# Stage seams of a three-layer network: the branch scale copied last, column sums by transposes, expert rows fetched by index

**Profiler page.** How to read it: one execution, slowest core, us unless ns; L and a number is a source line. 1 busy time by engine, 2 the same in 40 slices (tenths; PEclk the granted TensorE clock), 3 DMA queues, 4 the chain that set the end, 5 groups by cost and what they waited for, 6 DMA issues and landing times.

```text
span 2340.3 us, 30207 instructions
## 1 busy us (share of the span) xinstructions
PE 2199.9 (94%) x11951; PEld 1858.5 (79%) x11951; DVE 1741.2 (74%) x1716; ACT 1317.2 (56%) x1394; POOL 93.5 (4%) x133
## 2 busy tenths in 40 slices
PE   6999999889999999999888899999999999999995
PEld 5977797779878685998786688888888787878784
DVE  6567686557754764676768698888888888898896
ACT  4654356445434423443553476767776767777773
POOL 2000000000010010001000000000000000000000
PEclk8999989989989998999898899999999999999998
DMA  9745663337876412667555399999999999999994
GB/s 327 249 177 197 231 218 113 145 143 253 291 246 218 145 40 100 238 239 281 198 186 198 139 380 338 373 346 378 338 372 347 376 357 366 363 350 372 347 374 179
DMA packets 245325, 615.99 MB, mean 263 GB/s; under 512 B 10826, under 2 KB 19381, under 8 KB 245173
## 3 DMA queue, kind: packets, MB, share of 16 engines
q1 hardware_dynamic: 226756, 530.27, 61.7%
q0 software_dynamic: 15712, 77.66, 9.4%
q10 hardware_dynamic: 2770, 6.83, 0.7%
HBM read 607.40 MB, written 11.53 MB: 264 GB/s over the span
## 4 chain that ended last, share of the span: by engine, by line
PE 70%; DVE 13%; DMA 9%; ACT 6%; issue 3%; POOL 0%; ACTq 0%; DVEq 0%; POOLq 0%; SPq 0%
PE ps L1462 17%; PE ps L695 15%; PE ps L1467 9%; PE ps L737 8%; PE ps L718 5%; DMA ring<-in_moe_w_up 4%; ACT w_high L2148 3%; DVE w_low L3118 3%; DVE ada L2190 3%; PE ps L781 2%; DMA ring<-in_moe_w_gate 2%; DVE ring_low L2181 2%; PE ps L1438 1%; DVE arena L2181 1%; DMA slab<-in_w_ada 1%
## 5 line engine op out<-in xcount | busy, mean ns | idle before, releaser
L3118 DVE TENSOR_TENSOR w_low<-ring,w_high 128x2048 fp32r<-128x2048 f32 x336 | 764.2, 2291 | 124.0 <-ACT w_high L2148 82.1
L2148 ACT CAST w_high<-ring 128x2048 fp32r<-128x2048 f32 x336 | 638.2, 1912 | 242.9 <-DMA ring<-in_moe_w_up 70.3
L1507 ACT CAST part_high<-ring 128x1024 fp32r<-128x1024 f32 x287 | 297.3, 1049 | 357.4 <-PE ps L737 150.3
L2181 DVE TENSOR_TENSOR ring_low<-ring,part_high 128x1024 fp32r<-128x1024 f32 x287 | 340.6, 1217 | 190.0 <-ACT part_high L1507 188.5
L1462 PE MATMUL ps<-w_high,tokens_hl 128*128 128x512 f32 x1792 | 448.7, 392 | 2.8 <-ACT w_high L2148 2.7
L1462 PEld LDWEIGHTS ps<-w_high,tokens_hl 128*128 128x128 f32 x1792 | 332.7, 188 | 73.8 <-ACT w_high L2148 5.8
L737 PE MATMUL ps<-part_high,arena_split 128*128 128x512 f32 x752 | 244.6, 407 | 14.0 <-DVE arena_split L2181 6.1
L1467 PE MATMUL ps<-w_low,tokens_hl 128*128 128x512 f32 x896 | 243.4, 393 | 2.8 <-DVE w_low L3118 2.7
L1462 PE MATMUL ps<-w_high,hidden_hl 128*128 128x512 f32 x896 | 224.5, 392 | 0.0
L1467 PEld LDWEIGHTS ps<-w_low,tokens_hl 128*128 128x128 f32 x896 | 165.6, 188 | 46.6 <-DVE w_low L3118 13.2
L1462 PEld LDWEIGHTS ps<-w_high,hidden_hl 128*128 128x128 f32 x896 | 166.4, 188 | 34.3
(11 more groups left out here) (277 smaller groups left out, 2270.5 us busy)
## 6 DMA issues: line engine op xcount, KB each, us to landing
ring<-in_moe_w_gate SPq DMA_DIRECT2D x56, 2048.0 KB, 8.8
ring<-in_moe_w_up SPq DMA_DIRECT2D x56, 2048.0 KB, 9.7
ring<-in_moe_w_down SPq DMA_DIRECT2D x56, 2048.0 KB, 9.6
slab<-in_ada_w POOLq DMA_DIRECT2D x64, 768.0 KB, 5.5
ring<-in_w_in SPq DMA_DIRECT2D x22, 2048.0 KB, 8.7
ring<-in_w_ff SPq DMA_DIRECT2D x16, 2048.0 KB, 8.7
ring<-in_cd_w_in SPq DMA_DIRECT2D x7, 2048.0 KB, 8.7
slab<-in_w_ada POOLq DMA_DIRECT2D x16, 768.0 KB, 5.2
```

The costliest lines, as they stand in the source:

```text
L1507: L(nc.scalar.copy(o, i), s)
L2148: nc.scalar.copy(high, whole).then_inc(sem("high_ready"), 1)
L2181: L(V.tensor_tensor(o, a, b, op), s)
L3118: V.tensor_tensor(low, whole, high.bitcast(F32), ALU.subtract).then_inc(sem("low_ready"), 1)
```

**Old kernel.**

| what | value |
|---|---|
| median of three runs | 2343.03 us |
| the profiled execution | 2342.23 us, span 2340.3 us |
| TensorE busy | 2199.9 us (94%) |
| VectorE busy | 1741.2 us (74%) |
| ScalarE busy | 1317.2 us (56%) |
| GpSimd busy | 93.5 us (4%) |
| read from and written to HBM | 264 GB/s over the span |

**Reference program.**

```python
for l in range(DEPTH_2):                       # one layer of another kind runs ahead of these two
    sh1, sc1, g1, sh2, sc2, g2 = jnp.split(cond @ ada_w[l] + ada_b[l], 6, axis=-1)
    hn = rmsnorm(x, norm_mix_w[l]) * (1.0 + sc1[:, None]) + sh1[:, None]
    ...
    x = x + g1[:, None] * mix
    hn = rmsnorm(x, norm_ffn_w[l]) * (1.0 + sc2[:, None]) + sh2[:, None]
    ...                                        # swiglu, or moe_swiglu in the last layer
    x = x + g2[:, None] * ffn

def moe_swiglu(h, router_w, router_b, wg, wu, wd):
    ...
    for e in range(N_EXPERTS):
        out = out + gates[..., e:e + 1] * swiglu(h, wg[e], wu[e], wd[e])
    return out
```

**Modification.** At each seam ScalarE evacuates its odd tiles of the first tokens as soon as the roots are out, then those of the second, splits each pair as it comes, and copies the branch scale last; VectorE evacuates the even tiles of the first tokens ahead of scaling the second. The waits of TensorE for the branch scale move to where its banks are written again. For units 1, 2, 4 and 5 the column sums become sixteen transposes on TensorE and a reduction over the free axis on VectorE; at units 2 and 4 the branch scale's product moves behind the first part of the chunk, and VectorE takes the shift ahead of the stage's last feeds. At the seam into ff1 two of the four parts of the first chunk are fed behind the residual. In the expert rounds the normed tokens are written to HBM once; TensorE turns the selection into token numbers by two products with one column, GpSimd fetches the 128 rows by index, and TensorE transposes them. The first round's slots are filled as before.

```diff
+            n_rounds = pool.value_load(rounds[0:1, 0:1], min_val=EXPERTS, max_val=ROUNDS)
+            slot_token = rounds[:, 2 + 2 * TT:3 + 2 * TT].bitcast(mybir.dt.uint32)
+            pool.wait_ge(sem("slot_tokens"), 1)
+            with pool.Fori(0, n_rounds) as i:
+                pool.indirect_dma_start(A(XN, D), None, token_rows, bass.IndirectOffsetOnAxis(ap=slot_token, axis=0)
+                                        ).then_inc(sem("tokens_fetched"), 16)
+                pool.wait_ge(sem("slot_tokens"), i + 2)
...
-                    pe.wait_ge(sem("gain_out"), u)
...
-                        if unit in SUMS_AT:
-                            pe.wait_ge(*{2: (sem("ff_relu"), 16), 4: (sem("sw_product"), 11)}[unit])
-                        modulation_columns(unit)
-                        if unit in SUMS_AT:
-                            modulation_gain()
+                        pe.wait_ge(*{1: (sem("y_low"), 8), 2: (sem("ff_relu"), 16), 4: (sem("sw_product"), 11),
+                                     5: (sem("cd_out1"), 14)}[unit])
+                        turn_modulation(unit)
...
+                            if unit and SUMS_AT.get(unit) == c and q == plan.parts_of[plan.stage[name][0] + c][0]:
+                                pe.wait_ge(sem("mod_taken"), unit + 2)
+                                modulation_gain()
...
-            def modulation_columns(u):
+            def turn_modulation(u):
                 pe.wait_ge(sem("ada_ready"), u + 3)
                 for j in range(2 * KT):
-                    mm = pe.matmul(ps[:, 1 if u in SUMS_AT else 3, j:j + 1], ada[:, j * P:(j + 1) * P], ones[:, 0:1],
+                    mm = pe.transpose(ps[:, j // 4, (j % 4) * P:(j % 4 + 1) * P], ada[:, j * P:(j + 1) * P], ident)
+                mm.then_inc(sem("mod_summed"), 1)
+
+            def modulation_columns(u):
+
+                pe.wait_ge(sem("ada_ready"), u + 3)
+                for j in range(2 * KT):
+                    mm = pe.matmul(ps[:, 3, j:j + 1], ada[:, j * P:(j + 1) * P], ones[:, 0:1],
                                    start=True, stop=True)
                 mm.then_inc(sem("mod_summed"), 1)
...
+            def number_tokens():
+
+                for t in range(TT):
+                    mm = pe.matmul(ps[:, 4, 0:1], select[:, t, :], con("token_number")[:, t:t + 1], start=(t == 0),
+                                   stop=(t == TT - 1))
+                mm.then_inc(sem("routed"), 1)
+
+            def turn_fetched():
+
+                for k in range(KT):
+                    mm = pe.transpose(ps[:, k // 4, (k % 4) * P:(k % 4 + 1) * P], xn[:, 0, k * P:(k + 1) * P], ident)
+                mm.then_inc(sem("gathered"), 1)
...
+                    if f == 2:
+                        pe.wait_ge(sem("expert_out"), i * 2 + 2)
+                        pe.wait_ge(sem("selected"), i + 2)
+                        number_tokens()
...
-                pe.wait_ge(sem("expert_out"), i * 2 + 2)
+                pe.wait_ge(sem("slot_tokens"), i + 1)
                 for f in range(GU):
                     for half in range(2):
...
                     if f == 0:
                         turn_hidden(i, GU - 1)
                     if f == 1:
-                        pe.wait_ge(sem("selected"), i + 2)
-                        gather(sem("gathered"))
+                        pe.wait_ge(sem("tokens_fetched"), i * 16 + 16)
+                        turn_fetched()
...
+                act.wait_ge(sem("mod_taken"), u + 2)
+                turned_odd(u, 0)
+                if u in H_OF:
+                    for r in range(5):
+                        if r < 4:
+                            turned_odd(u, 1, (2 * r + 1,))
+                        if r:
+                            act.wait_ge(sem("h_odd"), u * KT + r)
+                            act.wait_ge(sem("h_even"), u * KT + r)
+                            h_high(u, r - 1)
+                else:
+                    turned_odd(u, 1)
                 act.wait_ge(sem("mod_summed"), 2 * u + 3)
                 copy(gain[:], ps[:, 2:4, :].rearrange("p a n -> p (a n)"), sem("gain_out"))
-                act.wait_ge(sem("mod_taken"), u + 2)
-                for t in range(TT):
-                    turned_odd(u, t)
-                if u in H_OF:
-                    L.settle()
-                    for r in range(4):
-                        act.wait_ge(sem("h_even"), u * KT + r + 1)
-                        h_high(u, r)
...
+            act.wait_ge(sem("x_scaled"), TT * 6)
+            act.dma_start(token_rows.rearrange("(t p) n -> p t n", p=P), A(XN, TT, D)).then_inc(sem("rows_moved"), 16)
...
-                bank = 1 if u in SUMS_AT else 3
                 dve.wait_ge(sem("mod_summed"), 2 * u + 2)
-                stt(shift[:, u % 2, 0:KT], ps[:, bank, KT:2 * KT], 1.0, norm_w, ALU.add, ALU.mult)
-                copy(shift[:, u % 2, KT:2 * KT], ps[:, bank, 0:KT], sem("mod_taken"))
+                sums = ps[:, 3, 0:2 * KT] if u == 3 else small[:, 576:576 + 2 * KT]
+                if u != 3:
+                    L(V.tensor_reduce(sums, ps[:, 0:4, :].rearrange("p b (j n) -> p (b j) n", n=P), AX.X, ALU.add))
+                    L.settle()
+                stt(shift[:, u % 2, 0:KT], sums[:, KT:2 * KT], 1.0, norm_w, ALU.add, ALU.mult)
+                copy(shift[:, u % 2, KT:2 * KT], sums[:, 0:KT], sem("mod_taken"))
...
-            def turned_even(u, tiles=range(0, KT, 2)):
+            def turned_even(u, t, tiles=range(0, KT, 2)):
                 dst = A(H_OF[u], KT, S) if u in H_OF else hT
-                for t in range(TT):
-                    dve.wait_ge(sem("h_turned"), TT * u + t + 1)
-                    L.settle()
-                    for k in tiles:
-                        ts(dst[:, k, t * P:(t + 1) * P], ps[:, 4 * t + k % 2, (k // 2) * P:(k // 2 + 1) * P],
-                           shift[:, u % 2, k:k + 1], ALU.mult, shift[:, u % 2, KT + k:KT + k + 1], ALU.add,
-                           s=sem("h_even"))
-                if u and u in H_OF:
-                    h_lows(u, range(4))
...
+                    if t:
+                        turned_even(u, 0)
                     norm_rstd(u, t)
                     norm_apply(u, t)
-                turned_even(u)
+                turned_even(u, 1)
+                if u in H_OF:
+                    h_lows(u, range(4))
...
-            feed(ff1)
             modulation_take(1, col("norm2_w", 0, 8))
+            feed(ff1, 0, 2)
             residual(1, A(4096, TT, D), lin0("mix_out") + 2)
+            feed(ff1, 2)
             tmp = A(0, 4, 512)
...
+                    if m == 12:
+                        dve.wait_ge(sem("routed"), i + 3)
+                        V.tensor_copy(rounds[:, 2 + 2 * TT:3 + 2 * TT], ps[:, 4, 0:1]).then_inc(sem("slot_tokens"), 1)
...
             for c in range(8):
                 if c >= 2:
                     pe.wait_ge(sem("ff_relu"), 2 * c - 2)
+                if c == 1:
+                    pe.wait_ge(sem("gain_out"), 1)
                 feature_chunk("ff1", c, 2 * (c % 2), first_of=None if c else 1)
```

More of the change, by code:

```diff
@@ L69, in constant_columns @@
         "slot_number": np.tile(np.arange(P) * 1.0, (P, 1)),
+        "token_number": np.arange(P)[:, None] + P * np.arange(TT)[None, :],
     }
@@ L308 @@
 SG, SBETA, SGC, SEG, SNGC, SBG, SNSINK, SWA = 224, 240, 256, 272, 304, 488, 480, 32
-XBC_TILES = 12
+XBC_TILES, DILATED_STEPS = 12, 8
 UNITS = 6
@@ L339, in build @@
         small = sb("small", 640)
-        rounds = ctx.enter_context(nc.sbuf_tensor("rounds", [P, 2 + 2 * TT], mybir.dt.int32))
+        rounds = ctx.enter_context(nc.sbuf_tensor("rounds", [P, 3 + 2 * TT], mybir.dt.int32))
         slot_of = sb("slot_of", TT, ROUNDS + 1)
@@ L463, in build @@
         expert_rows = nc.dram_tensor("expert_rows", ((ROUNDS + 1) * P, D), F32, kind="Internal").ap()
+        token_rows = nc.dram_tensor("token_rows", (TT * P, D), F32, kind="Internal").ap()
         moe_gate, moe_up, moe_down = w["moe_w_gate_2"][0], w["moe_w_up_2"][0], w["moe_w_down_2"][0]
@@ L688, in feature_chunk @@
                             done = 4 * SPLIT_UNITS.index(first_of) + (k1 + 1) // 2
-                            if first_of and k0 == 0 and x_ == 0:
-                                pe.wait_ge(sem("gain_out"), first_of)
                             pe.wait_ge(sem("h_low" if x_ else "h_high"), done)
@@ L881, in attn_scores @@
                     mm = pe.matmul(o, qT[:, h, t * P:(t + 1) * P], kT[:, h, 0:n], start=True, stop=True)
-                mm.then_inc(sem("at_scores"), 1)
+                mm.then_inc(sem("scores"), 1)
             def attn_turn(i):
-                pe.wait_ge(sem("at_probs"), i + 1)
+                pe.wait_ge(sem("probs"), i + 1)
                 if i >= 1:
@@ L904, in attn_apply @@
                         b += 1
-                mm.then_inc(sem("at_pv"), 1)
+                mm.then_inc(sem("pv"), 1)
             def gate_part(i, terms):
@@ L1092, in _ @@
             wt = weights("kva", 0)
```

(64 more changed lines are left out.)

**Predicted.** The prediction saw TensorE idling between stages, and TensorE (122.92 of 124 us) and DMA (0.96) both near their limits in expert rounds; 10.6 + 5 + 2 + 10 = 27.6 us off 2343.03, predicting 2315 us, between 2298 and 2334.

**Effect.** The edit saved 1.1% of the run time.

The changed kernel takes 2321.11 us in the median of four runs (2311.27 to 2326.09), against 2345.27 us for the kernel before in its runs up to then: a ratio of 0.9889 with a 95% interval of 0.9855 to 0.9923. The prediction had been 2315 us, between 2298 and 2334.

A forecast was written before the change was run, and what follows sets the result against it.

The forecast's parts named there:

- the column sums: At four units, sixteen transposes (2.1 us) replace column sums costing TensorE 3.47 us; about 5 us saved.
- the expert rounds: In eight rounds 2.3 us of TensorE goes each, 18 us in all; with little DMA left to speed up, 10 us counted.
- The new order of the handover: At each of five seams, copying the branch scale last and evacuating first tiles early saves about 2.1 us, 10.6 us total.
- The order of feeding: At one seam, feeding only half of the first chunk ahead of the residual saves perhaps 2 us more.
- the half MB of fetched rows: In each expert round the fetch adds half a MB to a 357 GB/s weight stream, 1.5 us of transfer.
- The danger named: In eight expert rounds, each row fetch holds up weights 5.88 us, losing 47 us; kernel ends at 2354 us; slower: 0.04.

**Why the total came out right and its parts did not.**

The kernel went from 2345.27 to 2321.11 us, where 2315 us had been forecast and the range held it. The main cause is at the seams between units: with them alone changed the kernel took 2325.16 us, 20 us under before, and with the expert rounds alone 2336.22 us, 9 us under. The forecast had 17.6 and 10 us. Within the seams the largest part is the column sums: transposes in place of one-column products are worth 12 us there, in TensorE's time and in the clock behind them, where the forecast had 5. The new order of the handover is worth 2.2 us, where it had 10.6. That these two errors nearly cancel is luck, and the total does not confirm the parts.

**The handover was put at 10.6 us and is worth about 2.** The step that failed is "about 2.1 us a seam, 10.6 us for five seams": ScalarE's early evacuation and late copy of the branch scale were to shorten every seam alike. It took one seam, ahead of the first feed-forward stage (ff1), where the branch scale's copy (490.83, 1.01 us) and all eight evacuations stood behind the second transposes, and multiplied it by five. With ScalarE's and VectorE's old order put back in the changed kernel, it took 2318.05 us against 2321.11, so the medians show nothing. The timelines do: from a seam's first transposes to the first matmul behind it, the five seams took 43.2 us before, 41.0 us in the changed kernel, and 43.2 us with the old order put back; in four more kernels with the new order it was 40.7 to 40.9 us. The order is worth 0.8, 0.8 and 0.6 us ahead of units 1, 3 and 4, 0.2 us at the last seam, and costs 0.2 us ahead of unit 2, where VectorE's own early evacuation puts off its scaling and no more is won. At the last seam most of these instructions had been hidden already, as the timeline of the kernel before shows:

```profile
1301.73 1.01 ACT L1507 COPY gain<-ps 128x1024 f32<-128x1024 f32 x1
...
1301.93 0.75 DVE L2185 TENSOR_SCALAR arena<-x,small 128x1024 f32<-128x1024 f32 x1
...
1302.74 1.09 PE L814 MATMUL ps<-consts,arena 128*128 128x128 f32 x8 [1.96 <-DVE arena L2185]
```

The copy runs beside the scaling that the transposes wait for. Moving it away frees ScalarE, which was not what this seam waited for. Even ahead of ff1 the order is not the whole gain: from the second transposes to the first matmul it was 4.86 us before, 2.66 us after the change, and 3.43 us in the changed kernel with the old order, so 0.8 of the 2.2 us are the order's. In the kernel before the copy was late there because the branch scale's product ran late and slowly, behind transposes that had followed a long gap:

```profile
485.67 1.97 PE L814 MATMUL ps<-consts,arena 128*128 128x128 f32 x8 [7.75 <-DVE arena L2185]
...
487.44 3.30 PE L804 MATMUL ps<-ada,consts 128*128 128x512 f32 x4
```

Its four matmuls took 3.30 us, against 1.88 us after the change.

**Part of the gain ahead of ff1 was handed back.** The branch scale's product now ends earlier, at 485.65, so GpSimd clears its accumulator at 485.71 for 2.66 us, in the middle of the handover, and VectorE's scaling of the second tokens took 1.91 us instead of 0.75 us, ending 0.54 us after the clearing did. Where the clearing started later, in the kernel with the whole chunk fed first, the same scaling took 0.75 us. The seam ahead of unit 3 has this overlap in both kernels: there the scaling took 3.04 us before and 2.83 us after, again ending about 0.54 us after the clearing. The Trainium skill, "SBUF — State Buffer", section "SBUF: two separate sides", states that VectorE operations in a 2-port performance mode and GpSimd operations share one port pair as an exclusive lock, so that whichever starts later blocks fully. A scaling that ends 0.54 us after the clearing agrees with that; in which mode it ran, no run here shows.

**The column sums were sized by their own time alone: 5 us, and they are worth 12.** The forecast took 3.47 us of one-column products against 2.1 us of transposes at one unit, and 5 us for four. It left out the clock: behind the one-column products the kernel before ran on at the lower of the two levels, 1.2 GHz, in the whole or a part of each stretch. Its busy time by stretch in the 5 us behind each of the four sums, with the granted clock as the third number from the end:

```profile
465.10:470.10 5.00, 5.00 (x16) 3.90 (x16) 0.00 (x0) 0.82 (x1) 0.00 (x0) 0.66 0.70 270
648.40:653.40 5.00, 5.00 (x9) 2.64 (x9) 0.00 (x0) 0.00 (x0) 1.26 (x1) 0.50 0.62 254
1073.30:1078.30 5.00, 5.00 (x12) 2.96 (x12) 0.00 (x0) 0.00 (x0) 2.25 (x1) 0.66 0.70 286
1283.10:1288.10 5.00, 5.00 (x12) 3.94 (x13) 0.24 (x2) 0.00 (x0) 0.00 (x0) 0.50 0.00 0
```

After the change three of them are at 1.00, that is 2.4 GHz, and the last at 0.83. With the one-column products put back into the changed kernel two of the four stretches fell to 0.66 and 0.50, one to 0.71, and one stayed at 1.00; with the products issued twice all four were at 0.50, and the kernel took 2363.53 us, 39 us over one set. That shows the mechanism and that the sums lie on the path. For the price of one set the medians are too coarse: with it the kernel took 2324.63 us, 3.5 us over the changed one, whose runs lie 15 us apart. The stretches from the first instruction of a unit's column sum to the next unit's first transposes, as differences of starts in the timelines (us), say 12 us:

| stretch of | before | after | one set | two sets |
|---|---|---|---|---|
| unit 1 | 24.2 | 14.7 | 18.0 | 24.8 |
| unit 2 | 42.3 | 37.9 | 42.3 | 49.1 |
| unit 4 | 61.6 | 59.3 | 60.2 | 68.1 |
| unit 5 | 20.6 | 15.6 | 19.0 | 27.5 |
| sum | 148.7 | 127.4 | 139.5 | 169.5 |

In four more kernels with transposes and the changed feeds the sum is 124.8 to 128.0 us. Of the 12.1 us between one set and the changed kernel 8.3 us are the products' own time (16.7 us busy against 8.4 us), which the forecast had at 5; the rest, some 4 us, is slower work behind them. Part of the difference between before and after is the order of feeding, told below. That the medians show less need not speak against it, as scatter that is not the sums' lies ahead of them: ahead of unit 1's sum, in code that these kernels share, the profiled execution of the changed kernel took 262.5 us from the first product of the down projections on, that with one set 259.2 us, and four others with transposes 257.1 to 259.2 us.

The Trainium skill, "TensorE: Matmul & The Clock Gate", section "What's actually happening", states that the throttled level is the default and that activity releases it. The trace of the seam ahead of ff1 agrees: eight transposes behind 7.75 us of idling took 1.97 us in the kernel before, and behind 1.58 us of idling 1.10 us in the changed one. The column sums add something to learn: by the profile TensorE was busy for all of the first one-column products (3.70 of the 3.70 us from 461.40 to 465.10, at a granted clock of 1.00), and the clock fell behind them all the same.

**The order of feeding was put at 2 us, and is worth some 3.** With all four parts of ff1's first chunk split ahead of the residual, and the column sums reduced behind them, the kernel took 2326.06 us, 5 us over the changed one, and TensorE idled 10.09 us ahead of the first transposes instead of 1.58 us. VectorE's two split instructions (2.36 us) and the reduction (2.28 us) stand in that gap, and the clock behind it is lower: eight transposes took 1.97 instead of 1.10 us, four products 3.62 instead of 1.88 us. But the changed kernel pays for the clock a little later: ff1's first 24 products took 5.2 us at a granted clock of 0.51, against 3.0 us at 1.00. From the column sum to the 25th product the difference is 5.3 us; without the reduction's 2.28 us some 3 us are left, an estimate.

**The expert rounds were sized about right, 10 us against 9.** The forecast had 2.3 us of TensorE spared a round, 18 us in eight; it was 2.0 us (3.57 us of selecting products against 1.03 us of transposes and 0.50 us of numbering products), 16 us in eight, and about half came out. A round fell from 123.9 to 122.9 us; with half the weight bytes and the same work it took 120.5 us in the one execution, and ScalarE's 186 us of waits for weights in seven rounds were gone. So what is missing is time in which weights arrive late. The forecast named the half MB of fetched rows beside it; leaving those transfers out brought 2316.59 us, 4.5 us less, but no shorter rounds in its profile (865.5 us for seven against 860.4), so their share stays open.

**The danger named did not come.** The forecast's way to a slower kernel was a weight stream held up by 5.88 us for each fetch. Rounds with the fetch are shorter than before, 122.9 us against 123.9.

What stays open is the rest of the seams' 20 us. The column sums with 12 us, the order of feeding with some 3 us and the order of the handover with 2.2 us make about 17; the 3 us rest on one pair of profiles. The earlier taking of shift and scale and the moved products of the branch scale were not taken apart.

**What to carry to other kernels.**

A saving read at one seam is multiplied by the number of seams only after the same instructions were looked at in each: here the order of one handover, put at 2.1 us a seam, was worth between 0.8 us and less than nothing. When a step keeps TensorE busy with products of one column, read the granted clock of the stretch behind it, as the slowed matmuls there cost time too: with the one-column products put back, those of unit 2 themselves took 2.1 us longer than the transposes, and the stretch behind them cost 2.3 us more. When two medians lie within their scatter, compare a stretch that begins and ends at the same instructions: six kernels with transposes agree within 0.1 us at unit 2 (37.9 us), where one kernel's whole runs lie 15 us apart. Once an engine has been relieved of its work in a stage with DMA at 0.97, halving the bytes for one look shows what the arrival of data takes back.

**What the runs showed of the hardware.**

TensorE's granted clock fell to its lower level behind one-column products, during the first of which the profile has the engine busy without a gap; it stayed at 1.00 behind 128-column transposes of the same tile at the first three sums. How much falls varies: one set of products left one of four stretches untouched, two sets took all four to 0.50 and cost 39 us more. Beside a GpSimd clearing of 128x3072 elements a VectorE scaling of 128x1024 took 1.91 us instead of 0.75 us, 2.11 us in the kernel with the old handover order, and 3.04 and 2.83 us at the seam ahead of unit 3. And the DMA engines took the fetched rows although their share was 0.97 before: it went to 0.99, and 360 GB/s to 367 GB/s in the seven rounds, which were no longer for it.
